# Two-layer hybrid decoder trunk on eight cores: attention jobs moved beside halved down projections, tap order and early casts changed

## The edit

All attention jobs go to the end of the up steps and to the down steps: one pair at step 23, and one at each half of the down steps. For this each down projection is cut into two halves of 12 matmuls (one PSUM group), with the jobs of the half step between them. The gelus of an a slot stay in batches of three to step 9 and go one by one from step 10, the last two together.

In every up step ScalarE saves the tail of each half by itself (two activations instead of one), and VectorE does both taps of the gate half before those of the value half, instead of tap 1 of both and then tap 2 of both.

Ten of the later casts (all of the layer 0 FFN's weights) are issued in the lead of slot 0, and the access pattern of each cast splits every row of 2048 elements into four of 512 instead of grouping whole rows by four. The positions are loaded once, and the cosine and sine tables have eight buffers each, placed over the FFN weight buffers.

```diff
     jobs = jobs_in_twos(t)
-    steps = [k for k in range(9, NPAIR) if k % 3] + list(range(NPAIR, 32))
+    steps = [NPAIR - 1] + [k / 2 for k in range(2 * NPAIR, 2 * 32)]
     values = []
     for at, two in zip(steps, jobs):
+        plan.setdefault(at, [])
         plan[at] += values + [("score", s, t, jn) for jn in two] + [("prob", s, t, jn) for jn in two] + sums_of(values, t)
         values = [("pv", s, t, jn) for jn in two]
-    plan[at + 1] += values + sums_of(values, t)
+    plan[steps[len(jobs)]] = plan.get(steps[len(jobs)], []) + values + sums_of(values, t)
...
             rope = [("ropecalc", s, t) for s in range(NSEQ) for t in range(NT)]
-            plan[-1] = merge(plan[-1], rope)
+            plan[-1] = merge(merge(plan[-1], rope), [("cast", 1)] * 10)
...
                 order.append(("up", s, l, t, step))
-                if batch == 1 and step > 0:
+                if batch == 3 and step <= 9:
+                    if step % 3 == 0 and step > 0:
+                        order.append(("gelu", s, l, t, (step - 3, step - 2, step - 1)))
+                elif step > 0 and not (batch == 3 and step == NPAIR - 1):
                     order.append(("gelu", s, l, t, (step - 1,)))
-                if batch == 3 and step > 0 and step % 3 == 0:
-                    order.append(("gelu", s, l, t, (step - 3, step - 2, step - 1)))
                 if step == NPAIR - 1:
-                    order.append(("gelu", s, l, t, (step,) if batch == 1 else (step - 2, step - 1, step)))
+                    order.append(("gelu", s, l, t, (step,) if batch == 1 else (step - 1, step)))
             elif ffn:
+                order.append(("down0", s, l, t, step - NPAIR))
+                order += plan.get(step + 0.5, [])
                 order.append(("down", s, l, t, step - NPAIR))
...
# TensorE
-                for k in range(NPAIR):
+                for k in range(NPAIR // 2) if kind == "down0" else range(NPAIR // 2, NPAIR):
                     if m == 0:
                         pe.wait_ge(actb_full, gelu_no[(s, l, t, k)] + 1)
...
# ScalarE, up step, after the eviction of half g
-                both = psum_t[:, b0 * 512:(b0 + 2) * 512].rearrange("p (a b) -> p a b", a=2)
-                act.activation(out=tails_f[s][l][:, c:48:NPAIR, :], in_=both[:, :, T - 2:T], func=AF.Copy).then_inc(ftail_full)
+                    act.activation(out=tails_f[s][l][:, ch, :], in_=ps[b][:, T - 2:T], func=AF.Copy).then_inc(ftail_full)
...
# VectorE, up step
-                dve.wait_ge(ftail_full, n_up + 1)
                 for g in range(2):
+                    ch = g * NPAIR + c
                     b, n = bank_of[u + (g,)]
-                    dve.scalar_tensor_tensor(... tap 1 ...).then_inc(tap_full)
-                for g in range(2):
-                    b, n = bank_of[u + (g,)]
+                    dve.wait_ge(ftail_full, 2 * n_up + g + 1)
+                    dve.scalar_tensor_tensor(... tap 1 ...).then_inc(tap_full)
                     n_tap += 1
                     dve.wait_ge(tap_full, n_tap)
                     dve.scalar_tensor_tensor(... tap 2 ...).then_inc(bank_free[b])
...
# GpSimd, cast
-            dst = wb[n].rearrange("(r c) -> r c", c=2048)[r:r + rr, :].rearrange("(a b) c -> b a c", b=4)
-            src = wf[n][r:r + rr, :].rearrange("(a b) c -> b a c", b=4)
+            dst = wb[n].rearrange("(r c) -> r c", c=2048)[r:r + rr, :].rearrange("r (b c) -> b r c", b=4)
+            src = wf[n][r:r + rr, :].rearrange("r (b c) -> b r c", b=4)
...
# SyncE: positions once; the first up load also waits for the stores of the cosine and sine tables
```

More of the change, by code:

```diff
@@ L211, in schedule @@
                 order.append(("up", s, l, t, step))
-                if batch == 1 and step > 0:
+                if batch == 3 and step <= 9:
+                    if step % 3 == 0 and step > 0:
+                        order.append(("gelu", s, l, t, (step - 3, step - 2, step - 1)))
+                elif step > 0 and not (batch == 3 and step == NPAIR - 1):
                     order.append(("gelu", s, l, t, (step - 1,)))
-                if batch == 3 and step > 0 and step % 3 == 0:
-                    order.append(("gelu", s, l, t, (step - 3, step - 2, step - 1)))
                 if step == NPAIR - 1:
-                    order.append(("gelu", s, l, t, (step,) if batch == 1 else (step - 2, step - 1, step)))
+                    order.append(("gelu", s, l, t, (step,) if batch == 1 else (step - 1, step)))
             elif ffn:
+                order.append(("down0", s, l, t, step - NPAIR))
+                order += plan.get(step + 0.5, [])
                 order.append(("down", s, l, t, step - NPAIR))
+            else:
+                order += plan.get(step + 0.5, [])
             if ffn and l == 0 and step > NPAIR:
@@ L335, in build_program @@
     Vsb = [[buf(f"V{s}{p}", [NB, 128], BF16) for p in range(2)] for s in range(NSEQ)]
+    at = place["at"]
     wup_s = [buf(f"wup{i}", [KD, 2, 128], BF16) for i in range(3)]
     wd_s = [buf(f"wd{i}", [NPAIR, 128], BF16) for i in range(2)]
+    f_at = place["at"]
+    place["at"] = at
+    Cst = [buf(f"Cst{i}", [T], BF16) for i in range(NSEQ * NT)]
+    Sst = [buf(f"Sst{i}", [T], F32) for i in range(NSEQ * NT)]
+    assert place["at"] <= f_at
+    place["at"] = f_at
+    ang = buf("ang", [T], F32)
+    zz = buf("zz", [T], F32)
+    zf = buf("zf", [T], F32)
+    place["at"] = f_at
     f_xn = buf("fxn", [KD, T], BF16)
@@ L342, in build_program @@
     f_sq = buf("fsq", [KD, T], BF16)
[L343 to L348, removed]
+    posi = buf("posi", [NSEQ * NT, T], I32)
     assert place["at"] <= at + NPAIR * T * 2
@@ L636, in tensor_program @@
                     i.then_inc(bank_full[b])
-            elif kind == "down":
+            elif kind in ("down0", "down"):
                 _, s, l, t, m = u
@@ L640, in tensor_program @@
                 b = m % 4
-                bk = take(b, u)
-                pe.wait_ge(wd_in[n % 2], 16 * (n // 2 + 1))
-                for k in range(NPAIR):
+                if kind == "down0":
+                    take(b, ("down", s, l, t, m))
+                    pe.wait_ge(wd_in[n % 2], 16 * (n // 2 + 1))
+                for k in range(NPAIR // 2) if kind == "down0" else range(NPAIR // 2, NPAIR):
                     if m == 0:
                         pe.wait_ge(actb_full, gelu_no[(s, l, t, k)] + 1)
-                    i = pe.matmul(bk, wd_s[n % 2][:, k, :], actb[:, k, :], start=k == 0, stop=k == NPAIR - 1)
-                i.then_inc(bank_full[b])
+                    i = pe.matmul(ps[b], wd_s[n % 2][:, k, :], actb[:, k, :], start=k == 0, stop=k == NPAIR - 1)
+                if kind == "down":
+                    i.then_inc(bank_full[b])
             elif kind == "proj":
@@ L888, in scalar_program @@
                                    scale=ffnc[:, l, ch, 2:3]).then_inc(facc_full)
-                if t > 0 and c == 0:
-                    act.wait_ge(fhalo_step, 4 * (nth[("fhalo", s, l, t)] + 1))
-                b0 = 2 * (c % 2)
-                both = psum_t[:, b0 * 512:(b0 + 2) * 512].rearrange("p (a b) -> p a b", a=2)
-                act.activation(out=tails_f[s][l][:, c:48:NPAIR, :], in_=both[:, :, T - 2:T], func=AF.Copy).then_inc(ftail_full)
+                    if t > 0 and c == 0 and g == 0:
+                        act.wait_ge(fhalo_step, 4 * (nth[("fhalo", s, l, t)] + 1))
+                    act.activation(out=tails_f[s][l][:, ch, :], in_=ps[b][:, T - 2:T], func=AF.Copy).then_inc(ftail_full)
             elif kind == "gelu":
@@ L908, in scalar_program @@
                 table("trig_and_small")
-                if n >= 2:
-                    act.wait_ge(rope_out[n % 2], 32 * (n // 2))
-                for i, dst in enumerate((Sst[n % 2], Cst[n % 2])):
+                for i, dst in enumerate((Sst[n], Cst[n])):
                     act.wait_ge(rope_step, 12 * n + 7 + 5 * i)
@@ L1072, in vector_program @@
                 acc = agv[n_up % 4]
-                dve.wait_ge(ftail_full, n_up + 1)
                 for g in range(2):
+                    ch = g * NPAIR + c
                     b, n = bank_of[u + (g,)]
-                    dve.scalar_tensor_tensor(out=acc[:, g, 1:T], in0=ps[b][:, 0:T - 1],
-                                             scalar=ffnc[:, l, g * NPAIR + c, 1:2], in1=acc[:, g, 1:T], op0=ALU.mult,
-                                             op1=ALU.add).then_inc(tap_full)
-                for g in range(2):
-                    b, n = bank_of[u + (g,)]
+                    dve.wait_ge(ftail_full, 2 * n_up + g + 1)
+                    dve.scalar_tensor_tensor(out=acc[:, g, 1:T], in0=ps[b][:, 0:T - 1], scalar=ffnc[:, l, ch, 1:2],
+                                             in1=acc[:, g, 1:T], op0=ALU.mult, op1=ALU.add).then_inc(tap_full)
                     n_tap += 1
                     dve.wait_ge(tap_full, n_tap)
-                    dve.scalar_tensor_tensor(out=acc[:, g, 2:T], in0=ps[b][:, 0:T - 2],
```

(31 more changed lines are left out.)

## The program it belongs to

```python
def conv_ffn(hn, w_up, conv_w, conv_b, w_down):          # D = 1024, D_FF = 3072
    up = causal_depthwise_conv(hn @ w_up, conv_w, conv_b)   # 3 taps over time
    gate, val = jnp.split(up, 2, axis=-1)
    return (jax.nn.gelu(gate) * val) @ w_down

def banded_sink_attention(q, k, v, sinks):               # blocks of 128, 16 heads, 2 kv heads
    ...
    scores = jnp.where(mask, einsum(q, k) * scale, MASK_VALUE)   # own block and the one before
    p = jnp.exp(scores - m)
    denom = p.sum(-1) + jnp.exp(sink - m)
    return (p / denom) @ v

h = h + recurrent_block(rms_norm(h), ...)                # layer 0
h = h + conv_ffn(rms_norm(h), ...)
k, v = shared_kv(h, ...)
h = h + swa_layer(rms_norm(h), k, v, positions, ...)     # layer 1
h = h + conv_ffn(rms_norm(h), ...)
```

## Baseline

| | |
|---|---|
| time, median of 3 | 4209.2 us (4200.43 to 4456.88) |
| the profiled execution's own time | 4197.23 us |
| its span (slowest core; all cores 4173.5 to 4195.7) | 4195.7 us |
| PE busy | 3454.0 us (82%) |
| VectorE, ScalarE, GpSimd busy | 2121.2, 2060.7, 1078.1 us |
| granted TensorE clock, mean of a core | 0.906 to 0.913 |
| ScalarE table loads | 239, 1283 ns each |
| DMA queue of the casts (software queue) | 53.67 MB, 9.6% of the time of 16 engines |
| DMA busy share in 40 slices, in tenths | `9769685542343433232343433223243443223244` |

### Profiler output for the unedited kernel

How to read it: one execution, slowest core, us unless ns; L and a number is a source line. 1 busy time by engine, 2 the same in 40 slices (tenths; PEclk the granted TensorE clock), 3 DMA queues, 4 the chain that set the end, 5 groups by cost and what they waited for, 6 DMA issues and landing times.

```text
span 4195.7 us, 55526 instructions; the slowest of 8 cores (4173.5 to 4195.7 us)
## 1 busy us (share of the span) xinstructions
PE 3454.0 (82%) x15640; PEld 1492.4 (36%) x15640; DVE 2121.2 (51%) x3224; ACT 2060.7 (49%) x3466; POOL 1078.1 (26%) x1412
## 2 busy tenths in 40 slices
PE   1256967898898988898898898898899899888899
PEld 0022323333333434333343434333344434333344
DVE  2444624546274564536366463636356374635444
ACT  1152723636365472646456273655547364564633
POOL 1050420312224051322316052231305133131312
PEclk6577988899999999999899999999899999899899
DMA  9769685542343433232343433223243443223244
GB/s 129 123 125 152 166 165 132 149 134 91 129 138 137 140 128 124 89 127 83 110 149 115 163 128 135 86 101 107 101 146 134 143 143 128 94 91 120 81 141 146
DMA packets 210663, 526.85 MB, mean 126 GB/s; under 512 B 57682, under 2 KB 67282, under 8 KB 210370
## 3 DMA queue, kind: packets, MB, share of 16 engines
q1 hardware_dynamic: 148322, 436.08, 31.7%
q0 software_dynamic: 52832, 53.67, 9.6%
q10 hardware_dynamic: 9216, 33.56, 2.2%
HBM read 556.66 MB, written 73.33 MB: 150 GB/s over the span
## 4 chain that ended last, share of the span: by engine, by line
PE 57%; ACT 13%; DMA 10%; DVE 9%; issue 7%; POOL 2%; ACTq 1%; SPq 0%; DVEq 0%; POOLq 0%
PE psum L635 25%; PE psum L646 13%; ACT L740 5%; PE psum L603 3%; DMA lw<-w_in_b 3%; PE psum L611 3%; PE psum L660 2%; PE psum L622 2%; DMA wd<-w_down_b 2%; ACT agv L904 2%; PE psum L731 2%; DVE acc L1034 2%; DVE lxn L981 2%; DMA wup<-w_up_b 1%; ACT agv L887 1%
## 5 line engine op out<-in xcount | busy, mean ns | idle before, releaser
L635 PE MATMUL psum<-fxn,wup 128*128 128x512 bf16 x6144 | 1518.9, 406 | 108.0 <-DVE agv L1083 80.0
L635 PEld LDWEIGHTS psum<-fxn,wup 128*128 128x128 bf16 x6144 | 624.7, 103 | 980.0 <-issue 380.8
L1076 DVE SCALAR_TENSOR_TENSOR agv<-psum,ffnc,agv 128x511 f32<-128x511 f32 x768 | 539.2, 743 | 653.6 <-ACT tails_f L893 653.6
L887 ACT ACTIVATE agv<-psum,ffnc 128x512 f32<-128x512 f32 x768 | 580.8, 774 | 559.6 <-PE psum L635 559.6
L646 PE MATMUL psum<-actb,wd 128*128 128x512 bf16 x3072 | 705.2, 388 | 74.0 <-DMA wd<-w_down_b 34.8
L1249 POOL TENSOR_TENSOR actb<-agv 128x512 bf16<-128x512 f32 x384 | 487.9, 1284 | 712.7 <-ACT agv L904 708.9
L1083 DVE SCALAR_TENSOR_TENSOR agv<-psum,ffnc,agv 128x510 f32<-128x510 f32 x768 | 535.5, 739 | 0.0
L977 DVE TENSOR_TENSOR h<-psum,h 128x512 f32<-128x512 f32 x256 | 176.4, 690 | 686.0 <-PE psum L646 513.1
L1234 POOL TENSOR_TENSOR agv<-agv,hal 128x4 f32<-128x4 f32 x288 | 58.2, 202 | 1776.6 <-DVE agv L1076 1776.4
L646 PEld LDWEIGHTS psum<-actb,wd 128*128 128x128 bf16 x3072 | 300.0, 99 | 473.2 <-issue 144.9
L595 PE MATMUL psum<-lxn,lw 128*128 128x512 bf16 x704 | 197.1, 430 | 193.1 <-DMA lw<-w_in_b 177.7
(11 more groups left out here) (112 smaller groups left out, 3356.3 us busy)
## 6 DMA issues: line engine op xcount, KB each, us to landing
wup<-w_up_b SPq DMA_DIRECT2D x384, 512.0 KB, 3.6
wd<-w_down_b SPq DMA_DIRECT2D x128, 768.0 KB, 5.1
w_up_b<-w_up POOLq DMA_DIRECT2D x12, 2048.0 KB, 92.3
lw<-w_in_b SPq DMA_DIRECT2D x88, 256.0 KB, 3.2
lw<-w_gate_b SPq DMA_DIRECT2D x88, 256.0 KB, 3.9
lw<-w_out_b SPq DMA_DIRECT2D x64, 352.0 KB, 6.1
xin<-x ACTq DMA_DIRECT2D x32, 512.0 KB, 7.9
lw<-w_q_b SPq DMA_DIRECT2D x64, 256.0 KB, 3.7
```

The lines of the kernel that those rows point to most:

```text
L635: i = pe.matmul(bk, w[:, k, g, :], f_xn[:, k, :], start=k == 0, stop=k == KD - 1)
L887: act.activation(out=acc[:, g, :], in_=ps[b], func=AF.Identity, bias=ffnc[:, l, ch, 3:4], scale=ffnc[:, l, ch, 2:3]).then_inc(facc_full)
L1076: dve.scalar_tensor_tensor(out=acc[:, g, 1:T], in0=ps[b][:, 0:T - 1], scalar=ffnc[:, l, g * NPAIR + c, 1:2], in1=acc[:, g, 1:T], op0=ALU.mult,
```

## A guess before measuring

TensorE was taken to bound the kernel, losing time in attention slots to waits and the low clock after them. Sum: 4205 - 175 + 32 - 35 - 25 = 4002 us, 4015 with unseen new waits; range 3940 to 4110.

## Measured

The edit cost 5.6% of the run time.

The changed kernel takes 4442.6 us (median of 4 runs, 4438.6 to 4443.1) against 4200 to 4209 us: ratio 1.056, 95% interval 1.0547 to 1.0574. I had forecast 4015 us.

The account below looks back on a forecast made before the run.

Parts of the forecast that it names:

- The early casts: At the start, DMA engines stand at 0.41 while the first slot computes; earlier casts fill that, gaining some 25 us.
- the contention: At the start, earlier casts contend with the first slot's own loads; no separate cost was given.
- The layout: Weight casts in chunks of 512 elements run at half speed; named only in the slower case, with no term in the sum.
- My strongest way to the other side: Half-speed casts delay the first three slots 200 us, down steps give most gain back: 4300 us; slower by over 2%: 0.04.
- Attention jobs and gelus: In eight attention slots, taking jobs out of up steps gains some 22 us a slot, 175 us, before 32 us for table switches.
- Half a projection: In down steps, half a projection takes 2.7 us and covers the mask chain of its pair of jobs.
- The charge of 4 us a slot: The switch of tables at step 23 remains in each attention slot, costing 4 us a slot, 32 us in all.
- Tap order: In all slots the gate half's bank comes free two taps earlier, returning half of 70.4 us of tap waits, 35 us.

## Review

### Why the prediction was wrong

**Main cause.** The new access pattern of the weight casts, four outermost parts of 512-element chunks, holds GpSimd. Put alone into the kernel before, it raised the time from 4208.3 to 4470.0 us; taken alone out of the changed kernel, it lowered the time from 4442.6 to 4076.0 us. The software queue's packets rise from 52832 to 209312 for the same 54 MB, GpSimd waits 32 to 60 us ahead of nearly every 2 MB cast, 825 us in all in the first 1000 us, the DMA engines run at a share of 0.24 to 0.43 while nothing but casts goes on, and GpSimd's own work, on which the other engines depend, waits behind the casts: TensorE stands still for 320.6 us at once. With the same 512-element chunks over an outermost dimension of 16 the packets are 52832 again, no cast is held, and the kernel takes 4185.8 us.

**How it holds GpSimd** is an inference that no run isolates, but one limit fits the holds looked at: the queue takes no cast that would bring it over some number between 15.0 and 16.4 thousand packets. Before, a row costs 52832 / 13040 = 4.05 packets, and eleven casts of 3696 rows in all, 15.0 thousand packets, go out without a pause; with ten more queued early in whole rows the twelfth (4208 rows, 17.0 thousand) is held 37 us, and the holds add up to 243.7 us. In the new layout a row costs 16.05: three casts (768 rows, 12.3 thousand) go out, and the fourth, of 560 rows, is held. One cast of 512 rows is 8.2 thousand packets, so two would be 16.4 thousand: one is in flight at a time, and they follow each other every 46 us. One cast keeps only some of the engines busy (a share of 0.31 where one runs alone), so it lasts 46 us and nothing fills the rest. The Trainium skill ("DMA: Bandwidth & Descriptors", section "Why a DMA increments its semaphore by 16 and not by 1") says that a DMA runs on the largest number up to 16 that divides the outermost dimension of both its patterns, so on 4 engines here. The share of 0.31 is near 4 of 16, and the 28.3 us of a cast over 16 against 59.2 us over 4 goes the same way. The outermost dimension was 4 before the change as well; it was harmless while many casts were in flight, and the DMA share then was 0.97 to 1.05 (60 to 160 us). Whether the fewer engines or the additional packets cost more stays open.

**The early casts: wrong sign.** I read the DMA share of 0.41 in the first slot as room that earlier casts fill, a gain of 25 us. They cost 69 us in whole rows (4076.0 against 4006.8 us) and 146 us in the new layout (4442.6 against 4296.2 us). In whole rows they raise the share to 1.0 from 180 to 240 us, and the first slot's own weight loads wait in it: TensorE is busy 14.2 instead of 33.3 us of these 60, and to 600 us it waits 186.1 instead of 108.5 us for loads. GpSimd is held for 243.7 us by these casts too, but TensorE's waits for its products stay at 15 us. I had named the contention and priced it at nothing. Room on the DMA engines in a stretch where TensorE waits for loads was not spare.

**The layout: named, but left out of the sum.** My strongest way to the other side was casts in small chunks at half speed, 200 us, as part of a case with a chance of 0.04. It cost 262 us alone and 367 us together with the early casts. This is the step that failed and turned the result: the sum has no term for the layout, and I had no row that priced it. An edit that touches every cast of a start in which the DMA engines are 0.9 busy deserved far more than that chance. The mechanism was also other than I said: the casts' share of the DMA engines' time is nearly the same (9.6% and 9.7%), and a single 2 MB cast lands sooner than before (46.0 against 92.3 us median), with no other cast beside it. What is lost is concurrency and GpSimd's time.

**Attention jobs and gelus: right, sized too low.** I forecast 22 us gained and 4 us lost in each attention slot, 143 us net in all. With the casts left as before, a cycle of four slots takes 913.2 us on average instead of 966.2, which is 26.5 us net for each attention slot if the two in a cycle made all of it, and the kernel takes 4006.8 us, ratio 0.9529 (0.9419 to 0.964), some 199 us less. From the loads of the second input tile to the end, TensorE's waits for masks fall from 101.7 to 21.8 us. TensorE's busy time falls as well, by 88 us in the whole run (3454.0 to 3365.7 us), at a mean granted clock of 0.926 instead of 0.908. No run divides the jobs' new place from the gelus' new batches. Half a projection takes 2.76 us and the second mask of the pair of jobs beside it ends 1.9 us after its start, as I had worked out. The charge of 4 us a slot for the change of tables is near the one slot that I read: the value products wait 2.11 us there, and the 12 matmuls behind them take 5.30 instead of 2.76 us at the lower clock.

**Tap order: no effect that shows.** I expected 35 us from freeing the gate half's bank earlier. In the changed kernel with its casts in whole rows, the old order and one tail for both halves give 4080.7 us, the new ones 4076.0 us, ratios 0.9697 (0.9674 to 0.972) and 0.9682 (0.9658 to 0.9705). TensorE's waits for the taps are 60.1 us in the later slots against 80.0 with the old order, so some of the wait went and the time did not. A likely reason, which no run tests, is what VectorE gives back: the second tap of a half now needs the one just ahead of it, and VectorE idles 81 us in all ahead of it where it idled none.

So the forecast of 4015 us was nearly the time of the change without its two edits to the casts (4006.8 us); partly by luck, since the attention term of 143 us was too small by some 56 us, if all of the 199 us is its work, and the terms for taps (35 us) and early casts (25 us) were gains that never came.

### What to carry to other kernels

Price every edit to the access pattern of a DMA transfer by itself: count the packets and the size of the outermost dimension before and after, and ask how many transfers can still be in flight. A queue issued by an engine that also computes can turn a full queue into a stall of the whole kernel, so look for waits named "issue" on that engine. And measure an interval between two marks only after checking which stages lie between them: moved work passes for a slowdown of the next slot.

### What the runs showed of the hardware that I had not expected

- A cast whose outermost dimension is 4 writes three packets of under 512 B beside every data packet: 209312 packets for 52160 chunks of 1 KB, and 52832 for the same chunks over 16. Before the change it is the same, 52832 for 13040 rows of 4 KB; the packets under 512 B are 39120 more than with 16 (57682 against 18562), three for each row.
- The issue of a cast can hold GpSimd, up to 60.0 us a time, 540.6 us in 12 issues. The profile shows it as a wait for "issue", not for a DMA. That the number of queued packets decides it (15.0 thousand pass, 16.4 thousand are held) is an inference.
- Casts in chunks of 1 KB written (2 KB read), dealt out over 16, cost the kernel no time against 4 KB (8 KB) over 4: 4185.8 us in one run against 4195.2 to 4233.1 us, though they took 11.8% of the engines' time instead of 9.6%. What the small chunk costs by itself was not measured.
